# Embedding stages of a two-block model: the input split moved up, one tile's scale and bias moved down, a wait cut into four

**Profiler page.** How to read it: one execution, slowest core, us unless ns; L and a number is a source line. 1 busy time by engine, 2 the same in 40 slices (tenths; PEclk the granted TensorE clock), 3 DMA queues, 4 the chain that set the end, 5 groups by cost and what they waited for, 6 DMA issues and landing times.

```text
span 2082.1 us, 24233 instructions
## 1 busy us (share of the span) xinstructions
PE 1968.7 (95%) x9028; PEld 1634.9 (79%) x9028; DVE 864.5 (42%) x1217; ACT 307.2 (15%) x596; POOL 1281.1 (62%) x831
## 2 busy tenths in 40 slices
PE   7989989999997999999899999988999989999998
PEld 6778778888886778788788888876777778888886
DVE  2458272343338410274543343366457940000234
ACT  1048120000003100163300000031221130000001
POOL 5488566667765555675576677755453446666675
PEclk9989999999998999799999999999998999999999
DMA  5310223333332222212233333322221122333332
GB/s 206 122 41 1 91 91 97 95 97 95 101 111 61 82 91 82 67 45 71 70 113 100 94 98 96 95 91 81 74 81 41 61 91 91 92 100 94 98 94 78
DMA packets 53407, 181.28 MB, mean 87 GB/s; under 512 B 6552, under 2 KB 9290, under 8 KB 53210
## 3 DMA queue, kind: packets, MB, share of 16 engines
q1 hardware_dynamic: 46512, 165.17, 25.6%
q10 hardware_dynamic: 6826, 15.11, 2.2%
HBM read 176.56 MB, written 3.70 MB: 87 GB/s over the span
## 4 chain that ended last, share of the span: by engine, by line
PE 85%; DVE 10%; POOL 2%; ACT 2%; issue 1%; DMA 0%; POOLq 0%; DVEq 0%
PE PS L569 82%; PE PS L719 2%; DVE X L1337 1%; PE PS L771 1%; POOL WL L481 1%; DVE X L1338 1%; DVE X L1299 1%; POOL WH L478 1%; DVE STL L1554 0%; DVE X L1399 0%; DVE XTL L1328 0%; DVE X L1282 0%; ACT PTH L1710 0%; ACT HT L1762 0%; DVE OT L1583 0%
## 5 line engine op out<-in xcount | busy, mean ns | idle before, releaser
L478 POOL TENSOR_SCALAR WH<-RW 128x1024 fp32r<-128x1024 f32 x303 | 357.9, 1181 | 714.3 <-PE PS L569 673.9
L481 POOL TENSOR_TENSOR WL<-RW,WH 128x1024 fp32r<-128x1024 f32 x303 | 771.7, 2547 | 25.3
L569 PE MATMUL PS<-XTH,WH 128*128 128x512 f32 x1168 | 464.4, 398 | 14.9 <-ACT HT L1762 11.8
L569 PE MATMUL PS<-XTL,WH 128*128 128x512 f32 x1168 | 461.4, 395 | 0.0
L569 PE MATMUL PS<-XTH,WL 128*128 128x512 f32 x1168 | 461.1, 395 | 0.0
L569 PEld LDWEIGHTS PS<-XTH,WH 128*128 128x128 f32 x1168 | 223.7, 192 | 65.1 <-ACT HT L1762 13.4
L569 PE MATMUL PS<-WL,HSH 128*128 128x512 f32 x688 | 267.6, 390 | 2.1 <-POOL WL L481 2.1
L569 PE MATMUL PS<-WH,HSL 128*128 128x512 f32 x688 | 267.7, 389 | 0.0
L569 PE MATMUL PS<-WH,HSH 128*128 128x512 f32 x688 | 267.6, 389 | 0.0
L569 PEld LDWEIGHTS PS<-XTH,WL 128*128 128x128 f32 x1168 | 223.2, 191 | 47.5
L569 PEld LDWEIGHTS PS<-XTL,WH 128*128 128x128 f32 x1168 | 223.7, 192 | 45.7
(11 more groups left out here) (308 smaller groups left out, 2286.3 us busy)
## 6 DMA issues: line engine op xcount, KB each, us to landing
RW<-stream SPq DMA_DIRECT2D x303, 512.0 KB, 3.5
BC<-gate_rows SPq DMA_DIRECT2D x16, 256.0 KB, 3.2
G<-gain_rows ACTq DMA_DIRECT2D x5, 512.0 KB, 3.6
XS<-xt ACTq DMA_DIRECT2D x4, 512.0 KB, 8.0
X<-x ACTq DMA_DIRECT2D x1, 2048.0 KB, 10.2
G<-bias_vecs ACTq DMA_DIRECT2D x4, 512.0 KB, 5.3
out<-X SPq DMA_DIRECT2D x4, 512.0 KB, 2.6
bias_rows<-QM ACTq DMA_DIRECT2D x1, 1536.0 KB, 6.9
```

The lines of the kernel that those rows point to most:

```text
L478: pool.tensor_scalar(WH[:, j % WS, :], RW[:, j % RAW, :], 1.0, 1.0, ALU.mult, ALU.mult).then_inc(hi_split, 1)
L481: pool.tensor_tensor(WL[:, j % WS, :], RW[:, j % RAW, :], WH[:, j % WS, :].bitcast(F32), ALU.subtract).then_inc(lo_split, 1)
L569: return pe.matmul(o, a, b, start=start, stop=stop)
```

**Old kernel.**

- time, median of 3 runs: 2082.52 us (2082.0 to 2083.22)
- profiled execution: its own time: 2083.9 us
- span of the profile: 2082.1 us
- mean granted TensorE clock: 0.965
- TensorE busy: 1968.7 us (95%)
- VectorE busy: 864.5 us (42%)
- ScalarE busy: 307.2 us (15%)
- GpSimd busy: 1281.1 us (62%)
- chain that ended last: PE / DVE: 85% / 10%

**Computes.**

```python
x = _layer_norm(DN_ALPHA * x + _sq_relu_mlp(x, w_up[i], w_down[i]), ln2_g[i], ln2_b[i])
gate = jax.nn.sigmoid(x @ ple_w_gate[i] + ple_b_gate[i])   # 1024 x 1024
x = x + gate * (p[i] @ ple_w_proj[i])                      # p[i]: 512 x 256
```

**Change tried.** The split of ER into EH and EL moves from the head of `embedding` into the boundary, behind the normalising of the last tile and ahead of the first split of XTH. Of the four scale-and-bias pairs on X, the last moves from the end of the boundary to behind the four gate sums of half 0. In the second half TensorE waits for each bank's gate sum on its own, ahead of the first matmul into it. The work itself is the same.

```diff
-            def tokens(c, bank, h=XTH, l=XTL, k_tiles=KD, new=0, steps=None):
+            def tokens(c, bank, h=XTH, l=XTL, k_tiles=KD, new=0, steps=None, freed=None):
...
                     for t in range(T):
+                        if freed is not None and k == 0:
+                            pe.wait_ge(emb_z, freed + t + 1)
...
-                    if half:
-                        pe.wait_ge(emb_z, 8 * layer + 4)
-                    tokens(c0, 0, new=0 if half else new)
+                    tokens(c0, 0, new=0 if half else new, freed=8 * layer if half else None)
...
-            def boundary(b, end):
+            def affine(n, t):
+                if t < T - 1:
+                    ve.wait_ge(centred, 3 * n + t + 1)
+                else:
+                    ve.wait_ge(last_centred, n + 1)
+                own(ve.tensor_tensor(X[:, t, :], X[:, t, :], G[:, 0, :], M))
+                ve.tensor_tensor(X[:, t, :], X[:, t, :], G[:, 1, :], A).then_inc(y_ready, 1)
+
+            def boundary(b, end, embedding_layer=None):
...
                     scale(T - 1)
+                if embedding_layer is not None:
+                    ve.wait_ge(gate_landed, 32 * (embedding_layer + 1))
+                    own(ve.tensor_copy(EH[:, :, :], ER[:, :, :]))
+                    ve.tensor_tensor(EL[:, :, :], ER[:, :, :], EH[:, :, :].bitcast(F32), SUB).then_inc(emb_ready, 1)
                 if b < 7:
...
                     ve.wait_ge(vec_landed, 32 * (n + 1))
-                    for t in range(T):
-                        if t < T - 1:
-                            ve.wait_ge(centred, 3 * n + t + 1)
-                        else:
-                            ve.wait_ge(last_centred, n + 1)
-                        own(ve.tensor_tensor(X[:, t, :], X[:, t, :], G[:, 0, :], M))
-                        ve.tensor_tensor(X[:, t, :], X[:, t, :], G[:, 1, :], A).then_inc(y_ready, 1)
-                    ve.wait_ge(y_ready, Y_BASE[b] + T)
+
+                    for t in range(T if embedding_layer is None else T - 1):
+                        affine(n, t)
+                    if embedding_layer is None:
+                        ve.wait_ge(y_ready, Y_BASE[b] + T)
...
-            def embedding(c, layer):
-
-                ve.wait_ge(gate_landed, 32 * (layer + 1))
-                own(ve.tensor_copy(EH[:, :, :], ER[:, :, :]))
-                ve.tensor_tensor(EL[:, :, :], ER[:, :, :], EH[:, :, :].bitcast(F32), SUB).then_inc(emb_ready, 1)
+            def embedding(c, layer, b):
+
                 for half in range(2):
...
                         ve.tensor_tensor(SG[:, t, :], PS[:, t, :], BG[:, w], A).then_inc(emb_z, 1)
+                    if half == 0:
+                        affine(BOUND[b][2], T - 1)
+                        ve.wait_ge(y_ready, Y_BASE[b] + T)
```

More of the change, by code:

```diff
@@ L1432, in _ @@
             split_hidden(FIRST["down0"], 32)
-            boundary(1, FIRST["ple0"])
-            embedding(FIRST["ple0"], 0)
+            boundary(1, FIRST["ple0"], 0)
+            embedding(FIRST["ple0"], 0, 1)
             boundary(2, 0)
@@ L1475, in _ @@
             split_hidden(FIRST["down1"], 32)
-            boundary(4, FIRST["ple1"])
-            embedding(FIRST["ple1"], 1)
+            boundary(4, FIRST["ple1"], 1)
+            embedding(FIRST["ple1"], 1, 4)
             boundary(5, 0)
```

**After the run.** Change in run time: -0.44%.

The changed kernel took 2073.33 us (median of 14 runs, 2064.46 to 2081.07), the kernel before 2082.43 us (14 runs, 2081.26 to 2085.30). The ratio is 0.9956, 95% interval 0.9939 to 0.9973: faster by 9.1 us. A second series of the same kernel, 8 runs beside 21 of the kernel before (median 2082.79), had a median of 2079.01 us, ratio 0.9977 (0.9960 to 0.9994). So it is faster both times, by 9.1 and by 3.8 us. Of all its 22 times, 6 lie between 2064.4 and 2067.1, 3 between 2071.6 and 2073.7, and 13 between 2076.9 and 2083.8; the 35 times of the kernel before in the two series have no such groups (2081.3 to 2085.3 us).

The account below looks back on a forecast made before the run. The prediction took TensorE as the limit where the change acts, held up by one VectorE chain. Gap 6.45 plus clock 2.1 less later first split 1.2, twice, gave 14.7 us saved: 2067.8, stated as 2068 us, range 2063 to 2074.

Parts of the forecast that it names:

- The gap ahead of the embedding product: In each embedding stage TensorE stands waiting for VectorE's EL, 6.47 us in the first layer and 6.43 in the second.
- The clock that the gap cost: Behind each gap, ten to eleven matmuls start 0.427 us apart instead of 0.227: about 2.1 us more a layer.
- EH and EL ahead of the first split cost 1.2 us a layer: At the boundary, EL done at about 635.6 us beside GpSimd's split makes the first split and TensorE about 1.2 us later.
- Scale and bias of the last tile and the waits by tile cost and bring nothing: Last tile's 3.2 to 5.4 us run under TensorE's products; sums (2.48 us) finish before the second half, so waits gain nothing.
- The strongest way to a slower kernel: Weight splits some 2 us late in eight chunks, first split 3 us late per layer: about 2088 us; slower at 0.02.
- The sum of 14.7 us: Over both embedding stages: 2 x (6.45 + 2.1 - 1.2) = 14.7 us off the whole kernel's time.

**Why the prediction was right in direction, and where it missed.**

The kernel became faster because VectorE now makes EH and EL, the high and low part of the embedding input, ahead of the gate product: TensorE no longer stands about 6.4 us ahead of each embedding product and no longer runs at the lower clock behind it. With that one move alone the kernel took 2070.13 us beside 2082.79, and in the changed kernel each of the two stages came out 7.8 us shorter. The forecast was 2068 us, with a range of 2063 to 2074. The first series' median of 2073.33 us lies 0.7 us inside that range, the second one's of 2079.01 us outside, and so do 13 of the 22 single times: that the first median fell inside is in part luck.

**The gap ahead of the embedding product goes away: right.** It was 6.47 and 6.43 us; with the change TensorE goes on in both layers without a wait.

**The clock that the gap cost comes back: right.** Behind the gap TensorE ran at 0.52 of full speed, the lower level of 1.2 GHz, with matmuls 0.427 us apart; with the change the same five microseconds show 1.00 and 24 matmuls instead of 13. By the Trainium skill, "TensorE: Matmul & The Clock Gate", section "Wait — 56ns, not 53.3ns?", matmuls of 512 columns start 426.7 ns apart at the lower clock, and the trace agrees (0.427 us). Gap and clock were put at 8.55 us a layer; the stretch from the first gate chunk to the embedding product's end became 9.0 us shorter in the first layer and 8.8 in the second (by the starts of GpSimd's splits of the same weight chunks in the two traces).

**EH and EL ahead of the first split cost 1.2 us a layer: right.** TensorE stood 3.69 instead of 2.49 us there. VectorE's cast took 2.84 us, as GpSimd's split ran until 633.24 us (start 630.57, duration 2.67); a normalising operation of the same size took 0.82 us without one. The Trainium skill, "SBUF — State Buffer", section "Who interferes with whom", says that of a VectorE instruction in a two-port mode, which a cast can be, and a GpSimd instruction the one that issues first holds the shared ports for its whole length and the other is blocked. The trace agrees: the cast ended 0.55 us behind the split.

**Scale and bias of the last tile and the waits by tile cost and bring nothing: right in the embedding stage, open for the whole kernel.** TensorE stood 0.30 us ahead of the second half with or without them. But with the split alone moved, the kernel took 2070.13 us (2066.36 to 2080.86), where the whole change took 2073.33 and 2079.01 us; with times in groups some 14 us apart, ten runs don't tell whether that is chance.

**The strongest way to a slower kernel, late weight splits and a first split 3 us late: it didn't happen.** TensorE waited 0.17 us for a weight split in the first layer's embedding stage, and the first split was 1.2 us late.

**The sum of 14.7 us reaches the end: this step failed.** The two stages brought what was forecast and a little more, 7.8 us each with the later first split taken off (forecast 7.35). Ahead of the attention steps of the second block the trace led by 14.3 us: 0.7 us were there ahead of the first stage, and 1.6 us were lost at the boundary behind the second. The measured gain was 9.1 us in one series and 3.8 in another. The prediction added up the two stages and took everything behind them as rigid. It isn't. In the gated linear attention, TensorE, VectorE and GpSimd take turns, and TensorE came to the last output tile before VectorE had finished it. In VectorE's order a product and a tap stand ahead of that tile's norm, and with GpSimd splitting beside them product, tap and norm took 11.7 us, against 8.2 in the kernel before, where GpSimd stood idle. TensorE waited 5.4 us in both traces of the changed kernel and in the one with the split alone moved, and not at all in the kernel before; the stage gave back 5.9 us of the lead in one trace of the changed kernel and 6.4 in the other. In these traces this wait is the main cause of the missing part. Moving the norm and the low part of that tile ahead of the taps speaks for it: the kernel before stayed where it was (2082.52 us), the changed one took 2069.11 us, 13.4 us less. It is not full proof, as these are six times and the one execution traced differs from the traces with the wait ahead of that point too. With the attention steps run behind the weight chunks instead of between them, so that both kernels have the same waits, the change was worth 18.95 us (2122.72 to 2103.77), of which 3.9 arose between the two embedding stages.

How the changed kernel gets there can be followed back in the traces. Up to the second output step the two run in step, 14.3 us apart to within 0.1 us over 17 weight chunks, and in both TensorE waits 3.88 us there for VectorE's low part STL of the state. Behind that wait the kernel before ran at the lower clock from 1595.06 to 1606.60 us, 11.5 us, the changed one only from 1582.17 to 1588.90, 6.7 us. Windows of TensorE around these places, the kernel before and then the changed one (not cut at the same work):

```profile
1592.00:1606.00 14.00, 10.94 (x47) 0.55 0.13 39
```

```profile
1582.00:1590.00 8.00, 8.00 (x39) 0.57 0.13 49
1590.00:1604.00 14.00, 10.88 (x56) 1.00 0.13 37
```

So TensorE gained 2.3 us and freed the next weight buffer earlier, and GpSimd's next split then fell on VectorE's norm of an earlier output tile. In the kernel before that norm had ended 0.2 us before the split began:

```profile
1609.03 1.14 DVE L1583 SCALAR_TENSOR_TENSOR OT<-OT,ORS,GN 128x128 f32<-128x128 f32 x4
1610.36 1.44 POOL L478 TENSOR_SCALAR WH<-RW 128x1024 fp32r<-128x1024 f32 x1 [15.91 <-PE PS L569]
```

In the changed kernel the split began 0.2 us behind the norm's start:

```profile
1593.46 4.16 DVE L1592 SCALAR_TENSOR_TENSOR OT<-OT,ORS,GN 128x128 f32<-128x128 f32 x4
1593.68 1.05 POOL L478 TENSOR_SCALAR WH<-RW 128x1024 fp32r<-128x1024 f32 x1 [13.54 <-PE PS L569]
```

The norm took 4.16 us instead of 1.14, and TensorE waited 3.89 us at the third output step, where the kernel before doesn't (at the fourth it is the other way round). Both other traces with the 5.4 us wait show the same norm at 4.1 us and the same wait at the third step. That the place of the lower clock starts this chain was only argued from these traces; no run sets it. Nor was an execution of near 2065 us of the changed kernel itself profiled, so it stays open whether the 6 of 22 that took 2064 to 2067 us escape the wait. The traces that fell into it entered the stage 11.2 to 14.3 us ahead. The two in which the last tile's norm was moved entered it 17.9 and 18.6 us ahead and had no wait at the third step, ahead of the place where they differ.

A second part of the scatter lies between the first embedding stage and the next layer's feed-forward part, where the second attention and its output product are (GpSimd's weight chunks 101 to 133). Three traces of kernels with the change (attention steps behind the chunks; norm moved; norm and low part moved) gained 3.6 to 3.8 us there on the kernel before, with a granted clock of 0.96 over the stretch instead of 0.95 (0.94 in two of the rest); three others gained nothing or lost up to 2.3 us. In the changed kernel with the norm and its low part moved, where the wait is gone, the times still lie in two groups, 2064 to 2067 and 2071 to 2074 us.

**What to carry to other kernels.**

A gain that is read from one stage is worth its size only if the stages behind it are rigid. Where another stage has engines that take turns, look in it for places where the limiting engine comes just in time (here 0.9 us behind the tile that it needed), and ask what stands ahead of that tile in the other engine's order, and what a third engine would do beside it if the work came in another phase (here VectorE's norm took 4.16 us instead of 1.14 beside GpSimd's split). Such a place can be repaired first: with the last tile's norm and low part moved ahead of the taps the old kernel took 2082.52 us against 2083.62, and the change then brought 13.4 us, in six runs. And when one reordering removes a wait, follow the data one step further: here moving the norm alone turned a wait of 5.4 us into one of 6.0.

Take more than three runs when the change moves the phase of the work: the first three times of this one lay between 2064.8 and 2073.7 us, the next eleven up to 2081.

**What the runs showed of the hardware.**

The changed kernel had times 19 us apart (2064.46 to 2083.73), with granted clocks between 0.963 and 0.970, while the kernel before stayed within about 4 us in 35 runs beside it, at 0.964 to 0.966 in 21 of them; in a later series of 17 two of its runs took 2088.94 and 2095.88 us, at 0.961. The slower runs go with the lower clocks: in the first series those of 2078 us and more had 0.964 to 0.965, those under 2068 had 0.968 to 0.970. By the Trainium skill, "TensorE: Matmul & The Clock Gate", section "What's actually happening", the same kernel meets a different number of slow matmuls from run to run, by how the clock's monitor stands when it starts. A clock that differs from run to run agrees with that; where in the kernel the slow matmuls of the untraced runs lay isn't known.

One VectorE operation took different times by the company it had. In the kernel before its product with two inputs, 128 x 1024, took 3.41 us when it began under GpSimd's split of 3.24 us, and ended 1.1 us behind it. It took 1.22 us when it began 0.3 us ahead of GpSimd's first instruction of the next split; then that one took 1.86 us, against 1.05 for the same instruction at 675.10 us.
